# Experts with every k tile in two parts, output biases summed once through the gates, one-hots written by GpSimd

**Profiler page.** One profiled execution on the slowest core, in us unless ns is written; L12 is line 12 of the kernel. 1 busy time (PEld: TensorE's weight loads), 2 busy tenths in 40 slices (PEclk: granted clock), 3 DMA queues, 4 the chain that ended last, 5 costly groups with the idle time before them and its releaser, 6 DMA issues. The chain is left out here.

```text
span 2912.3 us, 27798 instructions
## 1 busy us (share of the span) xinstructions
PE 2630.7 (90%) x10492; PEld 1802.4 (62%) x10492; DVE 1679.5 (58%) x2368; ACT 1266.4 (43%) x1763; POOL 86.9 (3%) x52
## 2 busy tenths in 40 slices
PE   4998779989986999999999999999976999989977
PEld 2443345434444777777777777777755988766656
DVE  3347855332126777777777777777774254536653
ACT  2432232210023556555656565555643352325652
POOL 0000000000001000000000000000020000000000
PEclk8988979999987999999999999999997999999988
DMA  7120000334314999999999999999992332332111
GB/s 258 58 72 30 29 15 22 108 108 138 130 56 182 353 345 347 344 342 351 349 350 344 348 343 353 346 349 348 357 360 68 106 112 87 87 94 73 58 48 40
DMA packets 200780, 575.74 MB, mean 198 GB/s; under 512 B 14776, under 2 KB 118328, under 8 KB 164352
## 3 DMA queue, kind: packets, MB, share of 16 engines
q1 hardware_dynamic: 176128, 515.93, 48.1%
q10 hardware_dynamic: 17600, 32.79, 3.1%
q0 software_dynamic: 6912, 25.17, 2.8%
HBM read 552.86 MB, written 20.99 MB: 197 GB/s over the span
## 5 line engine op out<-in xcount | busy, mean ns | idle before, releaser
L1565 DVE TENSOR_TENSOR rounded_ring<-ring,rounded 128x1024 fp32r<-128x1024 f32 x384 | 446.8, 1219 | 23.4 <-ACT rounded L1559 23.2
L1473 PE MATMUL bank<-rounded 128*128 128x512 f32 x1280 | 415.2, 406 | 2.7 <-ACT rounded L1559 2.7
L1475 PE MATMUL bank<-rounded 128*128 128x512 f32 x1280 | 395.8, 390 | 0.0
L1559 ACT ACTIVATE rounded<-ring 128x1024 fp32r<-128x1024 f32 x384 | 375.1, 1059 | 3.1 <-DMA ring<-in_w_gu 1.4
L1565 DVE TENSOR_TENSOR rounded_end<-work,rounded 128x1024 fp32r<-128x1024 f32 x256 | 296.3, 1218 | 11.3 <-ACT rounded L1559 6.9
L1473 PEld LDWEIGHTS bank<-rounded 128*128 128x128 f32 x1280 | 236.1, 188 | 73.0 <-issue 26.8
L1475 PEld LDWEIGHTS bank<-rounded 128*128 128x128 f32 x1280 | 240.7, 188 | 51.7
L139 PE MATMUL bank<-h_hi,w_hi 128*128 128x512 f32 x576 | 238.1, 413 | 26.6 <-DVE y_lo L2597 13.7
L1559 ACT ACTIVATE rounded<-work 128x1024 fp32r<-128x1024 f32 x256 | 249.9, 1059 | 9.0 <-DMA work<-in_w_dn 9.0
L1478 PE MATMUL bank<-rounded_ring,rounded 128*128 128x512 f32 x768 | 237.1, 390 | 0.0
L1499 PE MATMUL bank<-ring,work 128*128 128x512 f32 x512 | 226.8, 596 | 0.4 <-issue 0.4
(11 more groups left out here) (303 smaller groups left out, 3519.3 us busy)
## 6 DMA issues: line engine op xcount, KB each, us to landing
ring<-in_w_gu SPq DMA_DIRECT2D x192, 1024.0 KB, 5.6
work<-in_w_gu SPq DMA_DIRECT2D x64, 1024.0 KB, 5.0
work<-in_w_dn SPq DMA_DIRECT2D x64, 1024.0 KB, 5.0
ring<-in_w_dn SPq DMA_DIRECT2D x64, 1024.0 KB, 6.2
ring<-in_a_w_in SPq DMA_DIRECT2D x24, 1024.0 KB, 5.2
ring<-in_w_ada SPq DMA_DIRECT2D x17, 1024.0 KB, 5.5
expert_rows<-work ACTq DMA_DIRECT2D x32, 512.0 KB, 5.3
ring<-in_w_in SPq DMA_DIRECT2D x15, 1024.0 KB, 5.2
```

The lines of the kernel that those rows point to most:

```text
L1473: pe.matmul(bank[:, :], lo, w_hi[:, n * 512:(n + 1) * 512], start=first, stop=False)
L1475: pe.matmul(bank[:, :], hi, w_hi[:, n * 512:(n + 1) * 512], start=False, stop=False)
L1559: act.activation(e_w_hi[h % E_HALVES], w, ACT.Copy).then_inc(S["e_hi"], 1)
L1565: dve.tensor_tensor(w_lo, w, e_w_hi[h % E_HALVES].bitcast(F32), ALU.subtract).then_inc(S["e_lo"], 1)
```

**Starting point.**

- median of 3 runs: 2915.98 us (2914.98 to 2916.17)
- profiled execution: 2914.05 us, span 2912.3 us
- TensorE matmul, busy in the span: 2630.7 us (90%)
- VectorE: 1679.5 us (58%)
- ScalarE: 1266.4 us (43%)
- GpSimd: 86.9 us (3%)

**Reference program.**

```python
logits = hf @ w_router + b_router
top_val, top_idx = lax.top_k(logits, 4)
gates = softmax(top_val)
...
def run_block(args):                      # the rows of one expert
    xb = h_pad[toks]
    gu = xb @ w_gu[e] + b_gu[e]           # 1024 -> 2048
    g, u = gu[:, :D_EXPERT], gu[:, D_EXPERT:]
    g, u = jnp.minimum(g, 7.0), jnp.clip(u, -7.0, 7.0)
    act = (u + 1.0) * (g * jax.nn.sigmoid(1.702 * g))
    return act @ w_dn[e] + b_dn[e]        # 1024 -> 1024
...
y = segment_sum(out * row_gate, row_tok)  # then x = x + g_f * y
```

**Change tried.** All eight k tiles of the up product are split. The output bias leaves the down product: before the experts, the gates are turned and multiplied by `b_dn`, and VectorE adds the result, scaled, to `xT`. GpSimd writes the one-hots. VectorE makes the lists of rows in rounds 1 to 4, and splits the remaining biases in round 0. ScalarE and VectorE come to the turned tokens after 12 halves of 16, where it was 8 of 12. Buffers move to make room, and the overflow path, which these inputs do not take, reuses semaphores (left out here).

```diff
-        PLAIN = 2
-        UP_HALVES, DOWN_HALVES = 2 * (DK - PLAIN), 8
+        UP_HALVES, DOWN_HALVES = 2 * DK, 8
...
         def pe_up(pe, e, lo, hi):
...
             for k in range(lo, hi):
-                w, arrived = chunk(f"up{e}", k)
-                if k < PLAIN:
-                    pe.wait_ge(*arrived)
-                    for n in range(4):
-                        ins = pe.matmul(psum[n][:, :], xeT[e % 2][:, k, :], w[:, 0, n * 512:(n + 1) * 512],
-                                        start=k == 0, stop=False)
-                    ins.then_inc(S["up_w"], 1)
-                    continue
                 for half in range(2):
-                    pe_half(pe, up_half(e, k, half), psum[2 * half:2 * half + 2], xeT_hi[e % 2][:, k - PLAIN, :],
-                            xeT_lo[e % 2][:, k - PLAIN, :], lower_chunk(f"up{e}", k)[:, 0, HALF * half:HALF * half + HALF], False)
+                    pe_half(pe, up_half(e, k, half), psum[2 * half:2 * half + 2], xeT_hi[e % 2][:, k, :],
+                            xeT_lo[e % 2][:, k, :], lower_chunk(f"up{e}", k)[:, 0, HALF * half:HALF * half + HALF], k == 0)
...
         def pe_down(pe, e):
...
-                            lower_chunk(f"down{e}", j)[:, half, :], k == 0)
-            pe_biases(pe, e, psum[6:8], 2 * D).then_inc(S["dn_done"], 1)
+                            lower_chunk(f"down{e}", j)[:, half, :], k == 0, k == DK - 1)
...
         def pe_experts(pe):
             pe.wait_ge(S["slot"], 1 + TT)
             pe.wait_ge(S["hd_copy"], 8)
             pe_pick(pe, 0)
+            for t in range(TT):
+                ins = pe.transpose(psum[6][0:E, t * P:(t + 1) * P], gate_1[:, t, :], ident)
+            ins.then_inc(S["gate_turn"], 1)
+            pe.wait_ge(S["gate_copy"], 1)
+            for k in range(DK):
+                if k >= 2:
+                    pe.wait_ge(S["xb"], k - 1)
+                pe.matmul(psum[6 + k % 2][:, :], b_dn[:, k * P:(k + 1) * P], gateT, start=True, stop=True
+                          ).then_inc(S["xb_mm"], 1)
             pe_turn_tokens(pe, 0)
             pe_pick(pe, 1)
-            pe.wait_ge(S["b_w"], 1)
...
         def act_rows_out(act, e):
-            act.wait_ge(S["dn_done"], e + 1)
+            act.wait_ge(S["w_used"], down_half(e, 3, 1) + 1)
...
         def act_experts(act):
+            act.wait_ge(S["gate_turn"], 1)
+            act.activation(gateT, psum[6][0:E, :], ACT.Copy, scale=1.0).then_inc(S["gate_copy"], 1)
             act.wait_ge(S["h_out"], 16)
             act_turned_tokens(act, 0)
-            act.wait_ge(S["b_w"], 1)
             for e in range(E):
                 if e >= 2:
                     act_rows_out(act, e - 2)
+                if e == 1:
+                    act.wait_ge(S["b_w"], 1)
                 if e:
                     act_turned_acted(act, e - 1)
-                act_upper(act, up_parts(e, 0, 8))
+                act_upper(act, up_parts(e, 0, 12))
                 if e + 1 < E:
                     act_turned_tokens(act, e + 1)
-                act_upper(act, up_parts(e, 8, UP_HALVES))
+                act_upper(act, up_parts(e, 12, UP_HALVES))
...
-        def dve_pick(dve, e):
+        def pool_pick(pool, e):
             if e >= 2:
-                dve.wait_ge(S["pick_mm"], e - 1)
+                pool.wait_ge(S["pick_mm"], e - 1)
             for t in range(TT):
-                dve.tensor_scalar(pick[e % 2][:, t, :], C("slot"), slot_of[:, t, e:e + 1], None, ALU.is_equal
-                                  ).then_inc(*(dstep.up() if t < TT - 1 else (S["pick"], 1)))
+                pool.tensor_scalar(pick[e % 2][:, t, :], C("slot"), slot_of[:, t, e:e + 1], None, ALU.is_equal
+                                   ).then_inc(*(pstep.up() if t < TT - 1 else (S["pick"], 1)))
...
         def dve_experts(dve):
             dve.wait_ge(S["slot"], 1 + TT)
-            dve_pick(dve, 0)
             dve_index(dve, 0)
-            dve.wait_ge(*dstep.now())
-            dve_rows(dve)
-            dve.wait_ge(S["b_w_hi"], 1)
-            dve.tensor_tensor(b_w[E:2 * E, :], b_raw[E:2 * E, :], b_w[E:2 * E, :].bitcast(F32), ALU.subtract
-                              ).then_inc(S["b_w"], 1)
-            dve_pick(dve, 1)
+            for k in range(DK):
+                dve.wait_ge(S["xb_mm"], k + 1)
+                dve.scalar_tensor_tensor(out=xT[:, k, :], in0=psum[6 + k % 2][:, :], scalar=mod[:, 40 + k:41 + k],
+                                         in1=xT[:, k, :], op0=ALU.mult, op1=ALU.add).then_inc(S["xb"], 1)
             dve_turned_tokens(dve, 0)
             dve_index(dve, 1)
             for e in range(E):
                 dve_select(dve, e)
-                if e + 2 < E:
-                    dve_pick(dve, e + 2)
                 if e:
                     dve_turned_acted(dve, e - 1)
-                dve_lower(dve, up_parts(e, 0, 8))
+                dve_lower(dve, up_parts(e, 0, 12))
+                if e == 0:
+                    dve.wait_ge(S["b_w_hi"], 1)
+                    dve.tensor_tensor(b_w[E:2 * E, :], b_raw[E:2 * E, :], b_w[E:2 * E, :].bitcast(F32), ALU.subtract
+                                      ).then_inc(S["b_w"], 1)
                 if e + 1 < E:
                     dve_turned_tokens(dve, e + 1)
                 if e + 2 < E:
                     dve_index(dve, e + 2)
-                dve_lower(dve, up_parts(e, 8, UP_HALVES))
+                dve_lower(dve, up_parts(e, 12, UP_HALVES))
...
+                if 1 <= e <= TT:
+                    dve_rows(dve, e - 1)
...
         def pool_experts(pool):
+            pool.wait_ge(S["slot"], 1 + TT)
+            pool_pick(pool, 0)
+            pool_pick(pool, 1)
             pool.wait_ge(S["h_out"], 16)
             pool_tokens(pool, 0)
             pool_tokens(pool, 1)
             for e in range(E):
+                if e + 2 < E:
+                    pool_pick(pool, e + 2)
                 if e + 2 < E:
                     pool_tokens(pool, e + 2)
```

More of the change, by code:

```diff
@@ L90, with __init__ @@
 class Tally:
-    def __init__(self, sem):
-        self.sem, self.n = sem, 0
+    def __init__(self, sem, n=0):
+        self.sem, self.n = sem, n
     def up(self):
@@ L164 @@
 vec_in con_in x_in narrow_in rel_in bias_out bias_in router_in h_out
-ring0 ring1 ring2 ring3 ring4 ring5 over_ring0 over_ring1 over_ring2 over_ring3
+ring0 ring1 ring2 ring3 ring4 ring5
 dve_step act_step pool_step
@@ L173 @@
 hf_raw hf log_mm hd_turn hd_copy top_sub top_exp top place_mm rows slot
-pick pick_mm idx xe0 xe1 xe_turn xeT_hi xeT b_w_in b_w_raw b_w_hi b_w sel e_hi e_lo w_used up_w up_done dn_done
+pick pick_mm idx xe0 xe1 xe_turn xeT_hi xeT gate_turn gate_copy xb_mm xb b_w_in b_w_raw b_w_hi b_w sel e_hi e_lo w_used up_done
 silu clip acted a_turn aT_hi aT ye ye_out0 ye_out1
 picked0 picked1 picked2 picked3 y_tok_in added
-over_xe over_bias over_ye over_picked over_dve over_act over_pe over_pool
-w_lo w_s_in ln_in b_s_in gate_w_in out_store
+over_xe over_picked w_lo w_s_in ln_in b_s_in gate_w_in out_store
 """.split()
@@ L275, in build @@
             plan_columns("out", io["w_out"][0], 256 * j, 256, (S["dense"], DENSE["out"] + 2 * j + 2))
-        PLAIN = 2
-        UP_HALVES, DOWN_HALVES = 2 * (DK - PLAIN), 8
+        UP_HALVES, DOWN_HALVES = 2 * DK, 8
         N_HALVES = UP_HALVES + DOWN_HALVES
         def up_half(e, k, half):
-            return (N_HALVES * e - DOWN_HALVES if e else 0) + 2 * (k - PLAIN) + half
+            return (N_HALVES * e - DOWN_HALVES if e else 0) + 2 * k + half
         def down_half(e, j, half):
@@ L290, in plan_up @@
             for k in range(DK):
-                free = (S["up_w"], PLAIN * e + k + 1) if k < PLAIN else (S["w_used"], up_half(e, k, 1) + 1)
-                plan(f"up{e}", io["w_gu"][0][e][k * P:(k + 1) * P, :].unsqueeze(1), 1, 2048, free)
+                plan(f"up{e}", io["w_gu"][0][e][k * P:(k + 1) * P, :].unsqueeze(1), 1, 2048,
+                     (S["w_used"], up_half(e, k, 1) + 1))
         def plan_down(e):
@@ L1305, in build @@
         index = [room.take(P, 1, dt=I32) for _ in range(2)]
-        xeT = [room.take(P, PLAIN, P) for _ in range(2)]
+        ye = [room.take(P, D) for _ in range(2)]
+        before_first = Room(work, room.at)
+        b_dn, gateT = before_first.take(E, D), before_first.take(E, T)
         s_act, u_act, acted = room.take(P, D), room.take(P, D), room.take(P, D)
-        ye = [room.take(P, D) for _ in range(2)]
         assert room.at <= SPLIT_AT, room.at
         split_room = Room(rounded)
-        xeT_hi, xeT_lo = ([split_room.take(P, DK - PLAIN, P) for _ in range(2)] for _ in range(2))
-        b_w = split_room.take(2 * E, 3 * D)
+        xeT_hi, xeT_lo = ([split_room.take(P, DK, P) for _ in range(2)] for _ in range(2))
+        b_w = split_room.take(2 * E, 2 * D)
         sel = [split_room.take(2 * E, P) for _ in range(2)]
+        b_raw = Room(work, SPLIT_AT + split_room.at).take(2 * E, 2 * D)
         aT, aT_lo = (split_room.take(P, DK, P) for _ in range(2))
```

(127 more changed lines are left out.)

22 lines of the change are left out of this document (11 added, 11 removed).

**Outcome.** The kernel now needs 3.6% more time.

The changed kernel takes 3021.43 us (median of four executions, 3019.14 to 3025.06) beside 2915.72 us for the kernel before (four executions): a ratio of 1.0364, with a 95% interval from 1.0346 to 1.0382. It is 105.7 us slower; 62 us had been forecast, and the range ended at 3008 us.

What follows compares the result with a forecast made beforehand. TensorE was taken to set the pace across the experts. Per expert -2.0 + 2.5 + 1.5 = +2.0 us, over 31 experts +62 us, gave 2978 us, 8 times in 10 between 2940 and 3008 us; slower 0.82.

Steps and rivals of the forecast that it cites:

- The whole tiles were cover: At an expert's start, TensorE has nothing to multiply until about 3.25 us without the whole k tiles: 2.15 us idle.
- VectorE's first remainder: At an expert's start, TensorE loses 0.35 us more for the first remainder of VectorE.
- The chain named: At an expert's start, ScalarE copies rows out (2 x 0.6 us), turned activations (2 x 0.6 us), then rounds (1.0 us).
- The second wait: Pick product waits for VectorE's remainder of the turned tokens: 2.4 us an expert, 1.5 us more than before.
- The work removed from TensorE: Per expert, 7.03 us of whole tiles and 0.45 us of bias matmuls go, 5.44 us of halves come: about 2.0 us less.
- the forecast of a round at full clock: Per expert, -2.0 us of TensorE work, +2.5 us at its start, +1.5 us at the pick product: +2.0 us.
- the first wait: At an expert's start, TensorE idles 2.15 us for the first rounded half and 0.35 us more for VectorE's remainder.
- what moves in and out was taken as even: At the kernel's start, eight bias products come in, row lists and part of the bias split leave; no net change.
- The strongest way to the other side: Across the experts, halves stand ready, both stalls stay as before, 32 x 2.0 us come off: 2852 us; faster 0.13.

**Why the prediction was right in its direction and too small.**

The main cause of the slowdown is that TensorE waits for the first split halves of every expert, 2.88 us a round, where it went on with the whole tiles before. Making only the first four halves of an expert earlier, ahead of ScalarE's copies, with nothing added or removed, took the kernel from 3021.43 to 2862.27 us; that is 1.9% below the kernel before. Putting the two tiles back whole took it to 2896.8 us.

- **"The whole tiles were cover" was right.** That TensorE would stand idle where the whole tiles had been was forecast at 2.15 us, with 0.35 us for VectorE's first remainder, and came as 2.88 us and about 0.5 us, 3.39 us together. The chain named was the one that held it: ScalarE copies rows out, copies the turned activations, and rounds the first half. What was short in it is the gaps between, such as 0.46 us between ScalarE's two pairs of copies.
- **The second wait, TensorE's pick behind VectorE's remainder of the turned tokens, was right in kind.** It was forecast 1.5 us longer. In a round without half clock it is 1.96 us for 0.90 before, 1.06 us longer.
- **The work removed from TensorE was nearly right**: 2.0 us forecast a round. With the tiles whole and the two bias matmuls dropped, a round was 0.82 us shorter than before (39.34 to 38.52). With the tiles split and the first four halves made early, it was 1.45 us shorter again when the pick waits are taken off (38.52 - 0.90 = 37.62 to 37.28 - 1.11 = 36.17). Together 2.27 us.
- **So the forecast of a round at full clock came out**: 3.39 + 1.06 - 2.27 = 2.18 us, and the trace has 41.52 us for 39.34. The forecast had 2.0. Thirty rounds of it are 66 us. That it came so close is in part luck: the first wait was 0.9 us too small, the second 0.4 us too large and the work removed 0.3 us too small, and the three errors nearly cancel.
- **The first term that failed is one that was left out: the clock.** The forecast priced each wait by its length alone. A TensorE that stood idle for 2 to 3 us in a round had 0.50 of its clock for 3.4 us or more in 25 of 30 rounds. That made the mean round 42.21 us, not 41.52, 21 us in thirty rounds. Without the wait at the round's start, in the kernel with four halves made early, the clock was 1.00 over the whole stretch from 1100 to 2100 us. The Trainium skill, in "TensorE: Matmul & The Clock Gate", part 1, says that a gate sets the array's clock to 1.2 or 2.4 GHz by how busy it has been lately. The trace agrees: the stretch after the idle time has 0.50, the stretch behind it 1.00.
- **The second is the start, where what moves in and out was taken as even.** The first full round began 18.0 us later, in three parts.
  - About 9 us are the bias products. The eight products with the output biases took 14.02 us, in front of the turn of the first tokens; leaving them out brought the first up product 8.9 us closer to the pick product and the whole to 3012.39 us.
  - About 7 us come in round 0. From the pick product to round 1 it is 60.35 us as changed, 53.2 us with the two tiles whole, and 43.9 us before. TensorE waits 6.37 us there for the rows of the second expert, where it waits 0.61 us with the two tiles whole, and its clock is at 0.50 from 931.6 to 941.8 us. Less cover is a part of this: TensorE's product ahead of that turn is 2.4 us shorter than with the tiles whole. The gather itself was also longer, 14.29 us on GpSimd beside 9.75 with the tiles whole and 10.54 before; each time it ended 0.8 us after VectorE's first run of remainders, which has twelve halves as changed and eight in the other two. No run changed the length of that run alone, so the shares stay open.
  - 1.6 us lie ahead of the pick product, which waits 5.12 us for GpSimd's one-hots where it waited 3.57 us for VectorE's.

  What was taken out of the start in return, the row lists and the split of the biases, gave little back: TensorE's wait for VectorE at the second pick product went from 3.04 to 0.62 us.
- 4.0 us behind the last full round were not followed up.

The errors are 21 + 18 + 4 us, and 4 us from the rounds, together 47 us: the two traces are 109 us apart where 62 were forecast (the medians 106).

The strongest way to the other side, that the halves stand ready when TensorE asks, gave 2852 us. The kernel with four halves made early comes near it, at 2862.27 us; the change itself did not order the work that way.

**What to carry to other kernels.**

Work that needs no preparation is worth more than its own time where it stands between an engine and operands that another engine has yet to make: before it is replaced by faster work, read what the preparing engines do in that time, and move their first pieces ahead of the copies that open a round. Price a wait of TensorE not by its length alone: look whether the granted clock falls behind it. And a product moved "out of the loop" is not free at the loop's door, where the work that it delays (here the turn of rows already gathered) could have started at once.

**What the runs showed of the hardware.**

- With one idle stretch of 2.88 us and one of 1.1 to 2.0 us in a round, and TensorE busy otherwise, the granted clock fell to 0.50 in 25 of 30 rounds, in most of them for 3.4 us, which is about 1.7 us of full clock. In some rounds it fell as the work was taken up behind the longer stretch (1508.4 us), in some about 1.5 us after the work was taken up behind the shorter (1.92 us idle until 1056.4, half clock from 1057.9); five rounds with the same two waits kept their full clock. With the first four halves made early, the one wait left was 1.1 to 1.5 us a round and the clock was 1.00 from 1100 to 2100 us.
- GpSimd's one-hot (128x128, one SBUF operand) took 0.60 us each while VectorE was idle, at the start, and 1.95 us in the rounds, where VectorE took 0.27 us for the same. VectorE's remainders, with both operands in SBUF, slowed from 1218 to 1239 ns in one of the two rings and went back to 1220 ns when the one-hots returned to VectorE. The Trainium skill, in "SBUF — State Buffer", section "Who interferes with whom", says that a VectorE instruction with two SBUF inputs contends with a GpSimd instruction that reads SBUF. These numbers agree, and in the rounds nearly all of the cost fell on GpSimd, where it was off the path.
- GpSimd's gather of the second expert's rows ended 0.8 us after VectorE's first run of remainders in all six traces: it took 14.29 to 15.07 us where that run had twelve halves, and 9.75 and 10.54 us where it had eight. TensorE waited 6.17 to 6.37 us for these rows where the run was long, and 0.61 and 1.30 us where it was short.
- VectorE at 89% and the transfers at 369 GB/s still fed TensorE without a wait at the start of a round.
